# A hybrid encoder block on eight cores: four state-space output tiles placed inside the first head pair, and a diagonal sum placed ahead of two weight splits

**Profile.** How to read it: one execution, slowest core, us unless ns; L and a number is a source line. 1 busy time by engine, 2 the same in 40 slices (tenths; PEclk the granted TensorE clock), 3 DMA queues, 4 the chain that set the end, 5 groups by cost and what they waited for, 6 DMA issues and landing times.

```text
span 768.7 us, 10053 instructions; the slowest of 8 cores (763.7 to 768.7 us)
## 1 busy us (share of the span) xinstructions
PE 736.0 (96%) x3716; PEld 604.7 (79%) x3716; DVE 618.6 (80%) x803; ACT 419.2 (55%) x601; POOL 194.2 (25%) x271
## 2 busy tenths in 40 slices
PE   6999999999999999999999999999799999899997
PEld 6898878888787888878888765886577777678885
DVE  3657988879799797997878977797678778899986
ACT  5544275544525235352353464775476666687874
POOL 1000303308144181441713585300121210000000
PEclk9999999999999999999999999999799999999999
DMA  6824211121221321234113165739223226979990
GB/s 218 203 92 162 83 56 56 60 105 56 79 51 59 102 77 61 74 110 112 74 55 76 55 184 183 243 111 302 79 82 137 88 105 177 338 221 346 330 331 36
DMA packets 29584, 103.22 MB, mean 134 GB/s; under 512 B 4064, under 2 KB 4448, under 8 KB 29408
## 3 DMA queue, kind: packets, MB, share of 16 engines
q1 hardware_dynamic: 28368, 99.43, 39.4%
q0 software_dynamic: 1024, 3.15, 3.0%
q10 hardware_dynamic: 144, 0.00, 0.0%
HBM read 100.99 MB, written 1.57 MB: 133 GB/s over the span
## 4 chain that ended last, share of the span: by engine, by line
PE 74%; DVE 13%; ACT 4%; issue 3%; POOL 3%; DMA 2%; DVEq 0%; ACTq 0%; POOLq 0%
PE proj L215 11%; PE proj L214 11%; PE proj L216 11%; PE tail_acc L214 3%; PE tail_acc L215 3%; PE tail_acc L216 3%; DVE w_lo L204 3%; PE turned L1038 2%; POOL x_weighted L591 2%; PE ps_state L1119 2%; DVE soft_top L1455 2%; DVE kT_lo L1442 2%; PE wide_bank L214 2%; PE turned L1100 2%; PE wide_bank L216 2%
## 5 line engine op out<-in xcount | busy, mean ns | idle before, releaser
L204 DVE TENSOR_TENSOR w_lo<-w_raw,w_hi 128x1024 fp32r<-128x1024 f32 (+1 forms) x116 | 147.1, 1302 | 55.4 <-ACT w_hi L199 54.7
L214 PE MATMUL proj<-hT,w_hi 128*128 128x512 f32 x384 | 156.8, 408 | 0.0
L215 PE MATMUL proj<-hT,w_hi 128*128 128x512 f32 x384 | 151.6, 395 | 0.0
L216 PE MATMUL proj<-hT,w_lo 128*128 128x512 f32 x384 | 151.1, 393 | 0.0
L199 ACT ACTIVATE w_hi<-w_raw 128x1024 fp32r<-128x1024 f32 (+1 forms) x116 | 117.6, 1047 | 56.5 <-PE proj L216 42.4
L786 DVE SCALAR_TENSOR_TENSOR conv_sum<-conv_in,vec,conv_sum 128x1024 f32<-128x1024 f32 x96 | 128.9, 1343 | 3.4
L214 PEld LDWEIGHTS proj<-hT,w_hi 128*128 128x128 f32 x384 | 72.2, 188 | 17.7 <-issue 1.7
L215 PEld LDWEIGHTS proj<-hT,w_hi 128*128 128x128 f32 x384 | 72.3, 188 | 17.2 <-issue 1.7
L216 PEld LDWEIGHTS proj<-hT,w_lo 128*128 128x128 f32 x384 | 72.2, 188 | 16.7
L574 POOL TENSOR_TENSOR conv_in<-conv_in,vec 128x14 f32<-128x14 f32 x48 | 12.1, 252 | 268.4 <-ACT conv_in L681 268.4
L735 ACT ACTIVATE conv_sum<-conv_sum 128x1024 f32<-128x1024 f32 x24 | 25.5, 1063 | 73.1 <-DVE conv_sum L786 72.9
(11 more groups left out here) (384 smaller groups left out, 1742.3 us busy)
## 6 DMA issues: line engine op xcount, KB each, us to landing
w_raw<-in_stream SPq DMA_DIRECT2D x120, 512.0 KB, 5.1
w_raw_ahead<-in_stream SPq DMA_DIRECT2D x49, 512.0 KB, 9.5
n_x<-in_x SPq DMA_DIRECT2D x8, 512.0 KB, 8.0
group_rows<-in_rows POOLq DMA_DIRECT2D x8, 256.0 KB, 5.2
w_raw<-in_stream SPq DMA_DIRECT2D x4, 352.0 KB, 8.9
scratch_y<-y_off POOLq DMA_DIRECT2D x8, 128.0 KB, 3.2
probs<-scratch_y SPq DMA_DIRECT2D x1, 1024.0 KB, 8.9
tail_post_row<-in_rows SPq DMA_DIRECT2D x2, 512.0 KB, 14.0
```

What stands on the lines that cost most here:

```text
L204: self.nc.vector.tensor_tensor(self.lo_of(n)[:, cs], self.raw_of(n)[:, cs], self.hi_of(n)[:, cs].bitcast(F32), ALU.subtract).then_inc(self ...
L214: pe.matmul(out, a[0], b[0], start=start, stop=False)
L215: pe.matmul(out, a[0], b[1], start=False, stop=False)
L216: return pe.matmul(out, a[1], b[0], start=False, stop=stop)
```

**Starting point.**

| what | value |
|---|---|
| time, three runs | 768.8, 769.32, 780.87 us (median 769.32) |
| profiled execution | 770.5 us, span 768.7 us on the slowest core (core 7) |
| spans of the cores 0 to 7 | 767.2, 767.7, 763.9, 767.1, 766.6, 763.7, 766.5, 768.7 us |
| mean granted clock, cores 0 to 7 | 0.992, 0.996, 0.998, 0.997, 0.997, 0.998, 0.995, 0.992 |
| busy, share of the span | PE 96%, PEld 79%, DVE 80%, ACT 55%, POOL 25% |
| chain that ended last | PE 74%, DVE 13%, ACT 4%, issue 3%, POOL 3%, DMA 2% |

**Reference program.**

```python
q, kv = rms_norm(q_lat) @ w_q_b, rms_norm(kv_lat) @ w_kv_b      # 16 heads; rotary part on q_pe, k_pe
attn  = block_attention(q_full, k_full, v)                      # softmax(q k^T * scale) v
y     = y_f + y_b + d_skip * xh                                 # two chunked state-space scans
y_ssm = rms_norm_by_group(y * silu(z)) @ w_ssm_out              # 2048 x 1024
y_mla = attn @ w_mla_out
mixed = (sigmoid(g_ssm) * y_ssm + sigmoid(g_mla) * y_mla) @ w_out
x = x + rms_norm(mixed)
x = x + rms_norm(relu(rms_norm(x) @ w_up) ** 2 @ w_down)
```

**Change tried.** The 16 output tiles of the state-space branch no longer run as one block. Twelve run first; then the keys of pair 0, from a small tile of their own (`T_K0`, 128x256) in the stream; then the last four tiles, with the scores of heads 0 and 1 ahead of the last two. The other seven pairs' keys lie in two tiles; the second of these is split in pair 1, and two of the early `w_mla_out` splits move back by one pair (`EARLY`). The second half of pair 1's keys goes to the first half of `ps_s[1]`, as pair 0's does, and waits for the exponential of head 1. In the state-space stage the diagonal sum of the last two groups (`s >= UNITS`) stands in front of the slot's weight splits.

```diff
-T_K = T_SSM + D_INNER // P
+SSM_FIRST = 12
+T_K0 = T_SSM + SSM_FIRST
+T_K = T_SSM + D_INNER // P + 1
...
-        return slice(0, 2 * KV_W if n < T_QLAT else KT * P)
+        return slice(0, 2 * KV_W if n < T_QLAT else 2 * P if n == T_K0 else KT * P)
...
+            def skip_sum(g):
+                dve.wait_ge(diag_mm, g + 1)
+                dve.wait_ge(skip_done, g + 1)
+                if g:
+                    dve.wait_ge(y_done, g)
+                nc.vector.tensor_tensor(y_part[:], right, y_skip[:], ALU.add).then_inc(y_diag, 1)
...
                 if s >= UNITS:
                     gated_sum(s)
+                g = at(s, 6)
+                if g is not None and s >= UNITS:
+                    skip_sum(g)
                 coming = list(slot_tiles(s + 1)) if s != 2 else []
                 for n in coming[:2]:
                     w.split_lo(dve, n)
...
-        EARLY = {1: 0, 2: 1, 4: 2}
+        EARLY = {2: 0, 3: 1, 4: 2}
...
-            return ps_s[1][:, 0:HALF] if (j, half) == (0, 1) else ps_k[:]
+            return ps_s[1][:, 0:HALF] if j < 2 and half == 1 else ps_k[:]
...
         @block.scalar
...
-            for n in range(T_SSM + 3, T_MLA):
+            for n in range(T_SSM + 3, T_K0 + 1):
                 w.split_hi(act, n)
-                if n == T_K - 1:
-                    split_q(0)
+            split_q(0)
+            w.split_hi(act, ssm_tile(12))
+            w.split_hi(act, ssm_tile(13))
             for s in range(2):
                 for half in range(2):
                     split_k(0, half, s)
-            for j in range(PAIRS):
+            w.split_hi(act, ssm_tile(14))
+            split_q(1)
+            w.split_hi(act, ssm_tile(15))
+            w.split_hi(act, T_K)
+            exp(0)
+            exp(1)
+            for s in range(2):
+                split_k(1, 0, s)
+            split_k(1, 1, 0)
+            split_p(0)
+            split_k(1, 1, 1)
+            for j in range(1, PAIRS):
...
+                if j == 1:
+                    w.split_hi(act, T_K + 1)
                 if j in EARLY:
                     w.split_hi(act, T_MLA + EARLY[j])
...
         @block.vector
...
-            for n in range(T_SSM + 3, T_MLA):
+            for n in range(T_SSM + 3, T_K0 + 1):
                 w.split_lo(dve, n)
-                if n == T_K - 1:
-                    split_q(0)
+            split_q(0)
+            w.split_lo(dve, ssm_tile(12))
+            w.split_lo(dve, ssm_tile(13))
+            for s in range(2):
+                for half in range(2):
+                    split_k(0, half, s)
+            w.split_lo(dve, ssm_tile(14))
+            maximum(0)
+            w.split_lo(dve, ssm_tile(15))
+            split_q(1)
+            inverse(0)
+            w.split_lo(dve, T_K)
+            maximum(1)
             dve.wait_ge(w.used, T_K)
             dve.wait_ge(gate_done, 2)
             nc.vector.tensor_tensor(partial[:], ps_pt[:], gate_ssm[:], ALU.mult).then_inc(gated, 1)
             for s in range(2):
-                for half in range(2):
-                    split_k(0, half, s)
-            for j in range(PAIRS):
+                split_k(1, 0, s)
+            inverse(1)
+            split_k(1, 1, 0)
+            split_p(0)
+            split_k(1, 1, 1)
+            for j in range(1, PAIRS):
...
+                if j == 1:
+                    w.split_lo(dve, T_K + 1)
...
         @block.tensor
...
+                if (j, half) == (1, 1):
+                    pe.wait_ge(exp_done, 2)
+                elif j:
+                    pe.wait_ge(k_lo, 2 * (2 * j + half))
...
             for k in range(2 * KT):
-                n = T_SSM + k
+                if k == SSM_FIRST:
+                    keys(0, 0)
+                    pe.wait_ge(v_lo, 2 * TT)
+                    keys(0, 1)
+                    turn_q(1)
+                n = ssm_tile(k)
                 pe.wait_ge(w.lo_done, n + 1)
...
                 if k == KT:
                     turn_q(0)
+                if k >= 2 * KT - 3 and k < 2 * KT - 1:
+                    scores(k - 2 * KT + 3)
...
-            keys(0, 0)
-            pe.wait_ge(v_lo, 2 * TT)
-            keys(0, 1)
-            turn_q(1)
-            for j in range(PAIRS):
+            keys(1, 0)
+            turn_p(0)
+            keys(1, 1)
+            for j in range(1, PAIRS):
                 more = j + 1 < PAIRS
                 scores(2 * j)
...
```

More of the change, by code:

```diff
@@ L981, in slot @@
                 g = at(s, 6)
[L982 to L987, removed]
+                if g is not None and s < UNITS:
+                    skip_sum(g)
                 for n in coming[2:]:
@@ L1280, in wait_v, with ssm_tile @@
                 engine.wait_ge(v_mm, i + 1 - i // TT)
+        TILE_ENDS = {0: T_K0 + 1, 4: T_K + 1, 7: T_K + 2}
         def wait_k(engine, j, half):
-            if j % 4 == 3 and half == 1:
-                engine.wait_ge(w.used, T_K + j // 4 + 1)
-            else:
-                engine.wait_ge(k_mm, 2 * j + half + 1 - j // 4)
+            if j in TILE_ENDS and half == 1:
+                engine.wait_ge(w.used, TILE_ENDS[j])
+            else:
+                engine.wait_ge(k_mm, 2 * j + half + 1 - sum(j > end for end in TILE_ENDS))
+        def ssm_tile(k):
+            return T_SSM + k + (k >= SSM_FIRST)
         @block.sync
@@ L1404, in _ @@
                     split_k(0, half, s)
-            for j in range(PAIRS):
+            w.split_hi(act, ssm_tile(14))
[10 more added lines that the diff above has]
+            for j in range(1, PAIRS):
                 more = j + 1 < PAIRS
-                if j:
-                    split_p(2 * j - 1)
+                split_p(2 * j - 1)
                 if more:
@@ L1419, in _ @@
                     split_k(j + 1, 1, 0)
-                if j:
-                    split_out(j - 1)
+                split_out(j - 1)
                 split_p(2 * j)
@@ L1554, in keys @@
             def keys(j, half):
-                n = T_K + j // 4
-                if half == 0 and j % 4 == 0:
+                n = T_K + (j - 1) // 4 if j else T_K0
+                if half == 0 and j in (0, 1, 5):
                     pe.wait_ge(w.lo_done, n + 1)
+                if (j, half) == (1, 1):
+                    pe.wait_ge(exp_done, 2)
+                elif j:
+                    pe.wait_ge(k_lo, 2 * (2 * j + half))
                 if j:
-                    pe.wait_ge(k_lo, 2 * (2 * j + half))
-                tile = w.parts(n, 2)
-                cs, hs = slice(j % 4 * P, (j % 4 + 1) * P), slice(half * HALF, (half + 1) * HALF)
+                    tile, at = w.parts(n, 2), (j - 1) % 4 * P
+                else:
+                    tile, at = [t[:, w.filled(n)].rearrange("p (k c) -> p k c", k=2) for t in (w.hi_of(n), w.lo_of(n))], 0
+                cs, hs = slice(at, at + P), slice(half * HALF, (half + 1) * HALF)
                 for k in range(2):
                     last = three(pe, k_bank(j, half), [t[:, k, cs] for t in tile], [t[:, k, hs] for t in latT], k == 0, k == 1)
-                last.then_inc(w.used if j % 4 == 3 and half == 1 else k_mm, 1)
+                last.then_inc(w.used if j in TILE_ENDS and half == 1 else k_mm, 1)
             def turn_q(j):
@@ L1697, in attended @@
                 last.then_inc(w.used, 1)
-            keys(0, 0)
-            pe.wait_ge(v_lo, 2 * TT)
-            keys(0, 1)
-            turn_q(1)
-            for j in range(PAIRS):
+            keys(1, 0)
+            turn_p(0)
+            keys(1, 1)
+            for j in range(1, PAIRS):
                 more = j + 1 < PAIRS
                 scores(2 * j)
-                if j:
-                    turn_p(2 * j - 1)
+                turn_p(2 * j - 1)
                 if more:
-                    if j:
-                        turn_q(j + 1)
+                    turn_q(j + 1)
                     keys(j + 1, 0)
                 scores(2 * j + 1)
[L1713 to L1716, removed]
+                probs_v(j - 1, 0, PV_FIRST)
                 if more:
                     keys(j + 1, 1)
-                if j:
-                    probs_v(j - 1, PV_FIRST, TT)
-                    turn_p(2 * j)
+                probs_v(j - 1, PV_FIRST, TT)
+                turn_p(2 * j)
             for n in range(2):
@@ L2095, in weight_stream @@
     tiles += [tile_of(values, 2, cs(j * HALF, HALF)) for j in range(2)]
-    tiles += rows_of("w_ssm_out")
-    tiles += [tile_of(keys, 2, cs(j * HALF, HALF)) for j in range(2)]
+    out_rows = rows_of("w_ssm_out")
+    tiles += out_rows[:SSM_FIRST] + [tile_of(keys, 2, cs(0, P))] + out_rows[SSM_FIRST:]
+    later = np.pad(keys[:, P:], ((0, 0), (0, P)))
+    tiles += [tile_of(later, 2, cs(j * HALF, HALF)) for j in range(2)]
     tiles += rows_of("w_mla_out") + rows_of("w_out")
```

**Effect.** Run time went down by 0.79%.

The changed kernel takes 765.12 us (median of 14 runs), the kernel before 771.49 us over the 14 runs beside it; a part of both series ran on dies with a lowered clock, and the ratio leaves those out: 0.9921, 95% interval 0.990 to 0.9942, which is 6.1 us of 770. The prediction was 764.6 us.

What follows compares the result with a forecast made beforehand. Bound: TensorE's supply of work between the last state-space output tile and the second head pair. Round and clock 5 us, less 0.6, plus 0.3: about 4.7 us of 769.3, so 764.6 us, likely 759.5 to 770.5.

Steps and rivals of the forecast that it cites:

- The bound: Between the last state-space output tile and the second head pair, TensorE lacks work: 2.65 us idle, then clock 0.53 and 0.54.
- The filled time: In the first head pair's round, output tiles and splits placed between its steps win 2 to 3 us.
- The clock: TensorE from 548 to 559 us: full clock would save about 4.8 us; about half of that was expected.
- The weight split moved into a head pair that had none: Head pairs, maximum to maximum: 12.2 us with such a split, 11.6 without, so 0.6 us is given back.
- The moved diagonal sum: State-space stage, ahead of the gate's splits: removes TensorE's 1.2 us wait; 0.3 us counted, as GpSimd's state weights end it.
- Slower on the other side: First pair: exponential waits and interleaved splits open new gaps, slow clock stays, pair ends some 3 us later, giving 772 us.

**Why the prediction was right, and which step missed.**

The main cause of the outcome: the four output tiles that now stand inside the first head pair fill the gaps that TensorE had there, and the filled gaps keep its clock up. With the whole change but for this placing of the tiles the kernel was 0.4% slower than before (time ratio to the kernel before 1.0039); with the tiles placed so and the diagonal sum left where it was it was faster (0.9947); the kernel before with unused products in the same gaps, which hold only the clock, reached 0.9968 against 0.9921 for the whole change. So about 2.5 us of the 6.1 are the clock; the rest, by difference, is filled time, less the 0.6 us given back by a weight split that moved.

- The bound. It was said that TensorE has no work between the last output tile and the second pair, and that half the clock follows. Right: on core 7 it was idle for 2.65 us from 537 to 548 us and then had a granted clock of 0.53 and 0.54 in the stretches to 559 us. What the one core hid is that five of eight cores had gaps like these and kept the full clock. The clock's share belongs to the three others only.
- The filled time. "2 to 3 us of the round" was expected, the round being keys, scores, maximum, exponential and transposes of the first head pair. On core 7, from the first product of the output tiles to the fifth maximum, idle time fell from 5.90 to 3.38 us, so 2.5 us; on the five cores at full clock it fell by 3.2 to 4.0 us. Right in size, and a little low for those five.
- The clock. Here a step missed. Core 7's stretch at half clock cost 4.8 us, and half of it, 2.4 us, was expected back, since short gaps remain around the second exponential. They do remain (0.90 us for the gated sum, 1.40 us for a key split), and yet the clock stayed at 1.00 on all eight cores: busy time for the same 226 matmuls fell by 5.0 us on core 7. The term was about 5 us on such a core, not 2.4. In the time of the slowest core it shows as less, as the cores that had kept the clock had only 4 to 6 us to win in the round, and once the clock holds any core may end last. That the unused products put the clock's share at 2.5 us there, next to the 2.4 counted, is luck: the 2.4 stood for half of the slow stretch staying slow, and none of it stayed.
- The weight split moved into a head pair that had none. 0.6 us was expected to be lost by it, and 0.6 us was lost: from VectorE's fifth to its fifteenth maximum it is 59.2 to 59.3 us before and 59.9 after.
- The moved diagonal sum. 0.3 us was expected; it is nothing. The wait of 1.2 us it removed came back as 1.2 us for ScalarE's `x_tok`, and the stretch around it is 72.2 us before and 72.2 to 72.8 after. GpSimd's state weights end this stage, as was said, and they end at the same moment of it, before as after.
- Slower on the other side. The forecast that new gaps could keep the clock low and give 772 us came true in the kernel that had the rest of the change and all 16 tiles in one block: waits of 2.7, 1.4 and 1.2 us on the one core that kept its clock, half clock for a while on the seven others, 774 us. With the tiles in those gaps it did not happen.

The sum was 4.7 us, measured 6.1: the direction and most terms held; the clock's term was half of what it was worth on the core it was read from, and the diagonal sum's was too large. With 2.5 us of idle time, 5.0 us of clock and 0.6 us given back the same sum is 6.9 us on core 7, whose span fell by 7.3 us.

**What to carry to other kernels.**

When an engine idles in a serial round at a seam between stages, look for independent work of the stage before that can be held back for the gaps; here four tiles were enough. Price the clock on every core, not only on the slowest: filling the gaps with unused products, shorter than the gaps, is a cheap run that tells its share from that of the work. And a wait that is taken away from an engine is only worth something if the next wait on the same chain does not end at the same moment.

**What the runs showed of the hardware.**

The clock did not fall on every core with the same gaps. On core 2 before, TensorE was idle for 1.18, 1.47 and 2.23 us in this round and stayed at 1.00; on core 7 gaps of 1.18 and 1.47 us were followed by 0.53. Of the core spans that the ratios rest on, 47 of 136 before had a mean clock under 0.995 (16 of 56 in one series, 31 of 80 in the other); with the smaller number of unused products in the gaps 1 of 48, with the change 3 of 88, with all of the change but the tiles' new place 20 of 40. The trace records the clock at 1.00 or 0.50 alone, the two levels of 2.4 and 1.2 GHz; 0.53 and 0.54 are means over a stretch. The Trainium skill (TensorE: Matmul & The Clock Gate, Part 1) says that the throttled clock is the default and that activity releases it; by that rule, filling the gaps with any product should keep the clock, and the run with unused products in the gaps agrees: 1.00 on all eight cores. Why one core fell and another did not was not found. The clock falls elsewhere too: between 660 and 671 us the profiled executions show a stretch at 0.50 on cores 3, 4 and 6 before and on cores 0 and 3 after, and these cores need 141.3 to 142.4 us from the fifteenth maximum to their end, the others 140.2 to 140.6. After, core 0 ends last. This part of the time the change does not touch.

GpSimd's speed depends on what VectorE does beside it. Core 7 before, VectorE and then GpSimd:

```profile
460.19 3.30 DVE L204 TENSOR_TENSOR w_lo<-w_raw,w_hi 128x1024 fp32r<-128x1024 f32 x2
```

```profile
460.70 1.70 POOL L639 TENSOR_TENSOR y_skip<-x_tok,group_rows 128x256 f32<-128x256 f32 x1
462.36 6.41 POOL L591 TENSOR_TENSOR x_weighted<-x_tok,state_weights 128x256 f32<-128x256 f32 x6
```

and after, where VectorE stood waiting for that very `y_skip`:

```profile
460.38 0.42 DVE L892 TENSOR_TENSOR y_part<-ps_chunk,y_skip 128x256 f32<-128x256 f32 x1 [1.25 <-POOL y_skip L641]
```

```profile
459.56 0.73 POOL L641 TENSOR_TENSOR y_skip<-x_tok,group_rows 128x256 f32<-128x256 f32 x1
460.25 7.39 POOL L593 TENSOR_TENSOR x_weighted<-x_tok,state_weights 128x256 f32<-128x256 f32 x6
```

The product took 1.70 us beside a weight split and 0.73 us without, on all eight cores; the six that follow then took 7.39 instead of 6.41 us, so the stage won nothing. The state weights of the whole trace before show the same: one took 0.61 us with VectorE idle or with one of its two inputs in PSUM (`y_off` from `ps_state`), and mostly 1.59 us beside a weight split. The Trainium skill (GPSIMD Engine Reference, section 1, Specifications) says that GpSimd shares its SBUF interfaces with VectorE and contends with VectorE's instructions that have two SBUF inputs; the weight split has two (`w_raw`, `w_hi`), and the trace agrees: 1.70 against 0.73 us.
